# Three dead pieces of memory join the raw places four units sooner, x tiles are split during the wait for the maximum, and the last turn stands two down products from the end

## The chip, the cores and the metric

The kernel runs on one Trainium2 chip, on 8 cores at once. The metric is the device time in microseconds of the slowest core, as a median over runs.

## The reference, cut to what matters

One layer of a streaming encoder works on 512 prompt tokens and 32 tokens of a running stream, with 1024 features:

```
h  = rmsnorm(x, g_mix)
qa, ka, va, qb, kb, vb, rb, a1, ga, gb = split(h @ w_in)
oa = sliding window attention with sinks and distance penalty (16 query heads, 4 key heads)
ob = gated linear attention (4 heads, decay from a1 @ w_a2)
x  = x + (sigmoid(ga) * oa + sigmoid(gb) * rmsnorm(ob) * silu(rb)) @ w_out
x  = x + (silu(h2 @ w_gate) * (h2 @ w_up)) @ w_down,   h2 = rmsnorm(x, g_ffn), width 2816
```

It returns the new x of both sequences, the new keys and values, and the states of the linear attention.

## The kernel before

Each core owns 64 prompt tokens and 4 tokens of the stream, 68 rows, and reads all the weights for them. Every float32 operand is split into a high part (rounded, by ScalarE) and a low part (the rest, by DVE), and each product is three matmuls: high x high, high x low, low x high (`three`, L426 to L428).

The weights come as 128 units in a fixed order. A unit is a tile of 128 x 1024 floats. For one unit, SyncE issues its DMA into a raw place (`load`, L373), ScalarE writes its high part into a ring of places (`high_parts`, L773), DVE writes its low part over the raw unit (`low_parts`, L1036), and TensorE multiplies with both and adds 1 to `unit_done`. The order is: 0 the low-rank gate, 1 to 4 keys of mixer B, 5 its values' columns, 6 to 9 its queries, 10 to 13 keys and values of mixer A, 14 to 21 its queries, 22 to 29 gate A, 30 to 37 the swish gate (RB), 38 to 45 gate B (GB), 46 to 53 values of mixer B (VB), 54 to 61 the output projection (OUT), 62 to 127 the feed-forward part (FF).

**Raw places.** `raw_places` writes down for each unit its place (`RAW_SLOT`) and how far `unit_done` must have come before SyncE may issue its DMA (`RAW_AFTER`, 0 where the place holds no unit before). SyncE goes through the units strictly in order, so a unit whose place isn't free holds up all behind it. There are eight regular places, w0 to w7. Others are tiles of the mixers that are dead at some time: two pieces of `glaq` (GLA, free once the scores of the linear attention are done, `att_done`; used once), `qAT`, `kv` (free once the attention's product with the values is done, `oa_done`), a piece of `big2` (used once), five pieces of the x tiles (OUT places, free once the product over tokens is done: `u_done` at its full count, 8), and two late ones. Here a unit of the last three kinds without an earlier user meets its wait in `load`:

```python
if RAW_SLOT[u] == S_GLA:
    sp.wait_ge(att_done, NT)
if RAW_SLOT[u] == S_KV and u >= U_VB and RAW_AFTER[u] == 0:
    sp.wait_ge(oa_done, 2)
    sp.wait_ge(side_out, 32)
if RAW_SLOT[u] == S_OUT and RAW_AFTER[u] == 0:
    sp.wait_ge(u_done, KC)
```

**The middle.** After the first half of RB, TensorE makes the scores of the attention (L560 to L567) and of the linear attention (L574 to L583), then the second half of RB and the first half of GB, turns the probabilities (L597 to L602), does the second half of GB, the product with the values (L613 to L618), and then the product over tokens: for each of 8 pieces of the features, the scores of the linear attention times the x tiles (`xk_hi`, `xk_lo`), which ends with `u_done`. It begins when all five x tiles are split. ScalarE copies x tiles 0 to 3 into `xk_hi` (L907), then does `gate(2)` (high parts up to unit 38 and a tanh, L893), then waits for DVE's maximum over the scores (`mx_ok`) and takes the exponentials (L912). After these both ScalarE and DVE go on with `high_parts(U_GB + 3)` and `low_parts(U_GB + 3)`, that is up to unit 40, and then split the scores of the linear attention (L921, L1269).

**The feed-forward part.** Its width is cut into 11 blocks of 256. `FF_ORDER` is the order of TensorE's steps: `gu i 0` and `gu i 1` (two units each: gate and up columns of block i), `turn i` (block i, gated by ScalarE L996 and DVE L1373, L1377, is transposed, L710, and split by ScalarE L1003 and DVE L1365) and `down i` (two units). ScalarE and DVE follow the same order, with high and low parts up to three units ahead. The end is the sum with x (L1390) and the DMA of y.

Of the kernel before, what the change touches and what calls it, by code (L numbers as in the profile page):

```python
# [66 lines left out]
NFF = D_FF // 256  # L67
UC = 1024
U_A1, U_KB, U_WV, U_QB, U_KV, U_QA, U_GA, U_RB, U_GB, U_VB, U_OUT, U_FF = 0, 1, 5, 6, 10, 14, 22, 30, 38, 46, 54, 62
# [2 lines left out]
OUT_ORDER = [(n, k) for k0 in (0, 4) for n in range(2) for k in (k0, k0 + 2)]  # L72
FF_ORDER = [("gu", 0, 0), ("gu", 1, 0), ("gu", 0, 1), ("gu", 1, 1), ("turn", 0), ("gu", 2, 0), ("down", 0), ("turn", 1),
            ("gu", 2, 1), ("down", 1)]
for _i in range(3, NFF):
    FF_ORDER += [("gu", _i, 0), ("turn", _i - 1), ("gu", _i, 1), ("down", _i - 1)]
FF_ORDER += [("turn", NFF - 1), ("down", NFF - 1)]
FF_UNITS = [_item for _item in FF_ORDER if _item[0] != "turn"]
U_OF = {_item: U_FF + 2 * _n for _n, _item in enumerate(FF_UNITS)}
N_UNITS = U_FF + 2 * len(FF_UNITS)  # L80
# [34 lines left out]
S_GLA, S_QAT, S_KV, S_BIG = RAW, RAW + 2, RAW + 3, RAW + 4  # L115
# [5 lines left out]
def raw_places():  # L121

    until = {S_KV: U_KV + 4, S_WORK: U_QA + 4, S_KAT: U_QA + 8, S_QAT: U_GA + 8}
    slots, after = [], []
    free = [(s, 0) for s in (*range(RAW), S_KV, S_WORK, S_KAT, S_QAT)]
    for u in range(U_VB):  # L130
        while u >= until.get(free[0][0], N_UNITS):
            free.pop(0)
        s, n = free.pop(0)
        slots.append(s)
        after.append(n)
        free.append((s, u + 1))
    free = [(s, n) for s, n in free if s < RAW]
    free = [(s, 0) for s in (S_GLA, S_GLA + 1, S_QAT)] + free
    free += [(S_KV, 0), (S_BIG, 0)] + [(S_OUT + i, 0) for i in range(EARLY_RAW)]
    once = (S_GLA, S_GLA + 1, S_BIG)  # L140
    for u in range(U_VB, N_UNITS):
        s, n = free.pop(0)
        slots.append(s)
        after.append(n)
        if s not in once:
            free.append((s, u + 1))
        if u == U_OUT + 12:
            free = [(S_LATE + i, U_OUT) for i in range(RAW_X - EARLY_RAW)] + free
    return slots, after


RAW_SLOT, RAW_AFTER = raw_places()
# [14 lines left out]
def layer_program(nc, x_tok, x_t, w_a1, w_units, w_a2, cols, rows, gffn, sections, consts, cache_kt, cache_v, state,  # L167
                  state_half, y, new_k, new_v, new_state_p, new_state_s):
    with ExitStack() as ctx:
# [97 lines left out]
        def xk_hi(j):  # L267
            if j < 2:
                return xb_hi[:, j * D:(j + 1) * D]
            if j < 4:  # L270
                return xb_lo[:, (j - 2) * D:(j - 1) * D]
            return work_r[0:NTOK[4], D:2 * D]
# [69 lines left out]
        def raw_part(u):  # L342
            return raw_slot[RAW_SLOT[u]][:, 0:unit_cols(u)]
# [4 lines left out]
        def high_part(u):  # L348
            return hi_slot[HI_SLOT[u]][:, 0:unit_cols(u)]
# [9 lines left out]
        @block.sync  # L359
        def _(sp):  # L360
            def load(end):

                for u in range(at[0], end):
                    if RAW_SLOT[u] == S_GLA:
                        sp.wait_ge(att_done, NT)
                    if RAW_SLOT[u] == S_KV and u >= U_VB and RAW_AFTER[u] == 0:
                        sp.wait_ge(oa_done, 2)
                        sp.wait_ge(side_out, 32)
                    if RAW_SLOT[u] == S_OUT and RAW_AFTER[u] == 0:
                        sp.wait_ge(u_done, KC)  # L370
                    if RAW_AFTER[u] > 0:
                        sp.wait_ge(unit_done, RAW_AFTER[u])
                    sp.dma_start(raw_part(u), w_a1 if u == U_A1 else w_units[u - 1]).then_inc(unit_in[RAW_SLOT[u]], 16)  # L373
                at[0] = end

            at = [0]
            sp.dma_start(col[:, :], cols).then_inc(col_in, 16)
            for i in range(2):
                c = slice(i * KC // 2 * TH, (i + 1) * KC // 2 * TH)
                sp.dma_start(xa_raw[:, c], x_t[0, :, c]).then_inc(xt_in[i], 16)  # L380
                load(U_KB)
            load(U_WV)
            sp.dma_start(wa2[:, :], w_a2).then_inc(wa2_in, 16)
            sp.dma_start(xb_raw[:, :], x_t[1]).then_inc(xt_in[2], 16)
            for i in range(2):
                sp.dma_start(xk_raw[:, 2 * i:2 * i + 2, :],
                             x_tok[2 * i * P:(2 * i + 2) * P].rearrange("(j p) d -> p j d", p=P)).then_inc(xk_in[i], 16)
            sp.dma_start(xk_raw[0:NTOK[4], 4, :], x_tok[4 * P:T]).then_inc(xk_in[2], 16)
            sp.dma_start(cst[:, :], consts).then_inc(cst_in, 16)
            load(N_UNITS)  # L390
            for i, (a, b) in enumerate(Y_PARTS):
                sp.wait_ge(y_ok, i + 1)
                sp.dma_start(y[0:OWN, a:b], y_sb[0:OWN, a:b]).then_inc(y_out, 16)
            sp.wait_ge(y_out, 16 * 2 * len(Y_PARTS))
# [356 lines left out]
        def _(act):  # L751
# [8 lines left out]
            def high_parts(end):  # L760

                for u in range(at[0], end):
                    s = RAW_SLOT[u]
                    act.wait_ge(unit_in[s], 16 * RAW_SLOT[0:u + 1].count(s))
                    if u == U_OUT:
                        act.wait_ge(u_done, KC)
                    if HI_AFTER[u] > 0:
                        act.wait_ge(unit_done, HI_AFTER[u])
                    if u == U_A1:
                        act.activation(stack, raw_a1.unsqueeze(2).broadcast_to([P, KC, 5, RANK]), ACT.Copy)\  # L770
                            .then_inc(hi_ready, 1)
                    else:
                        act.activation(high_part(u), raw_part(u), ACT.Copy).then_inc(hi_ready, 1)  # L773
                at[0] = max(at[0], end)
# [108 lines left out]
            def gate(i):  # L883

                high_parts(U_GA + 4 * i + 4 + (LOOK if i < 5 else 3))
                act.wait_ge(unit_done, U_GA + 4 * i + 4)
                if i >= 4:
                    act.wait_ge(gate_ok, i - 1)
                if i < 2:
                    act.activation(g_swa[:, i * 512:(i + 1) * 512], ps[0:ROWS, MAIN[i], :], ACT.Tanh, scale=rhalf)\  # L890
                        .then_inc(gate_ok, 1)
                else:
                    act.activation(th[0:ROWS, i % 2, 0:512], ps[0:ROWS, MAIN[i % 2], :], ACT.Tanh, scale=rhalf)\  # L893
                        .then_inc(gate_th, 1)
# [8 lines left out]
                ins = act.activation(by_head(qAT8, 8), src[:, :, ROWS - 8:ROWS], ACT.Copy, scale=g_q)  # L903
            ins.then_inc(qat_ok, 1)

            for j in range(4):
                act.activation(xk_hi(j), xk_raw[:, j, :], ACT.Copy).then_inc(xkhi_ok, 1)  # L907
            gate(2)

            act.wait_ge(mx_ok, 1)  # L910
            for p in range(PAIRS):
                act.activation(Pp[:, p, :], Pp[:, p, :], ACT.Exp, bias=nm[:, p:p + 1], accum_out=se[:, p:p + 1])  # L912
            act.activation(Ps, Ps, ACT.Exp, bias=nm[:, 8:9], accum_out=se[:, 8:9])
            act.activation(es, es, ACT.Exp).then_inc(p_ok, 1)
            high_parts(U_GB + 3)

            by_h = lambda t: t.rearrange("p (h n) -> p h n", h=HEADS_B)
            for j in range(1, NT):
# [100 lines left out]
        def _(dve):  # L1019
# [8 lines left out]
            def low_parts(end):  # L1028

                for u in range(at[0], end):  # L1030
                    dve.wait_ge(hi_ready, u + 1)
                    if u == U_A1:
                        dve.tensor_tensor(stack[:, :, 1, :], raw_a1, stack[:, :, 0, :].bitcast(F32), ALU.subtract)\  # L1033
                            .then_inc(lo_ready, 1)
                    else:
                        dve.tensor_tensor(low_part(u), raw_part(u), high_part(u).bitcast(F32), ALU.subtract)\  # L1036
                            .then_inc(lo_ready, 1)
                at[0] = max(at[0], end)
# [171 lines left out]
            def gate(i):  # L1210
                n = i % 2
                c = slice(n * 512, (n + 1) * 512)
                t = th[0:ROWS, n, 0:512]
                dve.wait_ge(gate_th, i - 1)
                if i < 4:

                    link(dve.scalar_tensor_tensor(out=g_gla[:, c], in0=t, scalar=1.0, in1=ps[0:ROWS, MAIN[n], :],
                                                  op0=ALU.add, op1=ALU.mult))
                    dve.scalar_tensor_tensor(out=halves(g_gla[:, c]), in0=halves(g_gla[:, c]), scalar=rquart,
                                             in1=rowv(R_GOB, DV, ROWS).unsqueeze(1).broadcast_to([ROWS, 2, DV]),  # L1220
                                             op0=ALU.mult, op1=ALU.mult).then_inc(gate_ok, 1)
                else:
                    dve.scalar_tensor_tensor(out=g_gla[:, c], in0=t, scalar=1.0, in1=g_gla[:, c], op0=ALU.add,
                                             op1=ALU.mult).then_inc(gate_ok, 1)
# [37 lines left out]
            link(dve.tensor_tensor(se, se, es, ALU.add))  # L1262
            link(dve.tensor_scalar(se, se, 2.0, None, ALU.mult))
            dve.reciprocal(se, se).then_inc(se_ok, 1)
            low_parts(U_GB + 3)
            for j in range(1, NT):
                n = NTOK[j]
                dve.wait_ge(atthi_ok, j)
# [271 lines left out]
```

## Time and profile before

| what | value |
|---|---|
| median of 3 runs | 283.65 us (lowest 283.37) |
| the profiled execution | 283.12 us |
| its span on the slowest core | 281.2 us |
| the other cores' spans | from 280.0 us |
| TensorE busy | 259.4 us (92%) |
| DVE busy | 231.8 us (82%) |
| ScalarE busy | 206.1 us (73%) |
| moved by DMA | 74.91 MB, mean 266 GB/s |

The profiled execution's span runs from the first to the last instruction of the slowest core; 1.9 us of its time lie around it. The shares are averages over stages with different limits.

### The profile page before, as it was taken

To read this page: it belongs to the slowest core of one execution; us is meant where nothing else is said; L and a number is where in the kernel's file an instruction comes from. 1 tells how busy PE (TensorE), PEld (TensorE's weight loads), DVE (VectorE), ACT (ScalarE), POOL (GpSimd) and SP (SyncE) were. 2 spreads that over 40 slices of the span, in tenths; PEclk is the share of its full clock that TensorE was granted. 3 is DMA by queue.
4 is the path that set the end of the run, shared out by engine and by line. 5 is a ranking of instruction groups with operands and counts; after the bars stand their busy time and mean duration, and the time that the engine had idled before them with its cause. 6 is when DMAs were issued, how large, how long until landed. Compare 5 with 4: busy or idle time off the path is not lost.

```text
span 281.2 us, 4076 instructions; the slowest of 8 cores (280.0 to 281.2 us)
## 1 busy us (share of the span) xinstructions
PE 259.4 (92%) x1470; PEld 187.1 (67%) x1470; DVE 231.8 (82%) x352; ACT 206.1 (73%) x331; POOL 11.6 (4%) x25
## 2 busy tenths in 40 slices
PE   0399999999999899989999999999999999999994
PEld 0389899767555578557888995655566566666552
DVE  2576738995999969999927579999999999999992
ACT  1757579989898895999326369678777877787950
POOL 0004000000000100000114000010000000000000
PEclk9999999999999999999999999999999999999999
DMA  6999997856598993699970999999999999999901
GB/s 124 320 331 339 323 347 227 236 153 211 177 269 245 329 305 123 186 304 321 350 207 5 219 334 309 329 345 337 338 327 327 315 323 338 340 348 331 306 11 42
DMA packets 21244, 74.91 MB, mean 266 GB/s; under 512 B 2878, under 2 KB 3168, under 8 KB 21096
## 3 DMA queue, kind: packets, MB, share of 16 engines
q1 hardware_dynamic: 20080, 71.91, 80.1%
q0 software_dynamic: 1120, 2.72, 3.1%
q8 instruction: 12, 0.20, 0.3%
q14 instruction: 8, 0.07, 0.1%
q10 hardware_dynamic: 24, 0.02, 0.0%
HBM read 73.94 MB, written 0.55 MB: 265 GB/s over the span
## 4 chain that ended last, share of the span: by engine, by line
PE 57%; DVE 25%; DMA 7%; ACT 5%; SPq 3%; issue 2%; DVEq 0%; ACTq 0%
PE ps L426 18%; PE ps L427 17%; PE ps L428 17%; DVE w_lo L1036 10%; DMA xk_raw<-x_tok 7%; SPq L373 2%; ACT glaq L848 1%; ACT work L912 1%; DVE work L1235 1%; DVE xa_lo L1036 1%; DVE kp_lo L1036 1%; DVE qAT_lo L1036 1%; DVE big L1146 1%; DVE big L1170 1%; DVE sm L1244 1%
## 5 line engine op out<-in xcount | busy, mean ns | idle before, releaser
L1036 DVE TENSOR_TENSOR w_lo<-w_raw,w_hi 128x1024 fp32r<-128x1024 f32 x66 | 77.9, 1217 | 11.0 <-ACT w_hi L773 7.3
L773 ACT ACTIVATE w_hi<-w_raw 128x1024 fp32r<-128x1024 f32 x66 | 66.5, 1050 | 5.0 <-PE ps L428 2.8
L426 PE MATMUL ps<-w_hi,xa_hi 128*68 128x512 f32 (+2 forms) x120 | 44.7, 373 | 3.9 <-DVE w_lo L1036 3.1
L428 PE MATMUL ps<-w_hi,xa_lo 128*68 128x512 f32 (+2 forms) x120 | 43.5, 363 | 0.0
L426 PE MATMUL ps<-w_hi,glaq_r 128*68 128x512 f32 x96 | 38.1, 397 | 1.4 <-DVE glaq_r L1365 0.7
L428 PE MATMUL ps<-w_hi,glaq_r 128*68 128x512 f32 x96 | 37.7, 393 | 0.0
L427 PE MATMUL ps<-w_lo,xa_hi 128*68 128x512 f32 (+2 forms) x92 | 33.9, 369 | 0.0
L427 PE MATMUL ps<-w_lo,glaq_r 128*68 128x512 f32 x70 | 27.5, 393 | 0.0
L426 PEld LDWEIGHTS ps<-w_hi,xa_hi 128*68 128x68 f32 (+1 forms) x120 | 17.2, 143 | 13.6 <-DVE w_lo L1036 4.9
L428 PEld LDWEIGHTS ps<-w_hi,xa_lo 128*68 128x68 f32 (+1 forms) x120 | 17.1, 143 | 7.6
L426 PEld LDWEIGHTS ps<-w_hi,glaq_r 128*68 128x68 f32 x96 | 13.3, 138 | 10.7 <-issue 1.6
L428 PEld LDWEIGHTS ps<-w_hi,glaq_r 128*68 128x68 f32 x96 | 13.2, 138 | 8.9
L427 PEld LDWEIGHTS ps<-w_lo,xa_hi 128*68 128x68 f32 (+1 forms) x92 | 13.0, 141 | 5.5
L458 PE MATMUL ps<-xa_hi,w_hi 128*80 128x272 f32 x8 | 3.5, 439 | 11.7 <-DVE w_hi L1033 11.7
L427 PEld LDWEIGHTS ps<-w_lo,glaq_r 128*68 128x68 f32 x70 | 9.7, 138 | 5.6
L1003 ACT ACTIVATE glaq_r<-ps 128x136 fp32r<-128x136 f32 x11 | 3.1, 283 | 13.9 <-PE ps L710 13.9
L426 PE MATMUL ps<-xa_hi,w_hi 128*128 128x272 f32 x40 | 12.1, 302 | 0.5 <-DVE w_lo L1036 0.5
L1036 DVE TENSOR_TENSOR xk_lo<-xk_raw,w_hi 128x1024 fp32r<-128x1024 f32 x10 | 11.8, 1217 | 0.5 <-ACT w_hi L773 0.5
L428 PE MATMUL ps<-xa_hi,w_lo 128*128 128x272 f32 x40 | 11.8, 296 | 0.0
L427 PE MATMUL ps<-xa_lo,w_hi 128*128 128x272 f32 x40 | 11.8, 296 | 0.0
L426 PE MATMUL ps<-xb_hi,w_hi 128*128 128x272 f32 x40 | 11.7, 292 | 0.0
L428 PE MATMUL ps<-xb_hi,w_lo 128*128 128x272 f32 x40 | 11.6, 289 | 0.0
(327 smaller groups left out, 628.9 us busy)
## 6 DMA issues: line engine op xcount, KB each, us to landing
w_raw<-w_units SPq DMA_DIRECT2D x79, 512.0 KB, 9.4
xk_raw<-w_units SPq DMA_DIRECT2D x13, 512.0 KB, 10.2
xb_raw<-w_units SPq DMA_DIRECT2D x8, 512.0 KB, 10.8
xa_raw<-w_units SPq DMA_DIRECT2D x8, 512.0 KB, 10.5
qAT<-w_units SPq DMA_DIRECT2D x7, 512.0 KB, 9.7
kv<-w_units SPq DMA_DIRECT2D x6, 512.0 KB, 12.1
xk_raw<-x_tok SPq DMA_DIRECT2D x2, 1024.0 KB, 17.8
xa_raw<-x_t SPq DMA_DIRECT2D x2, 544.0 KB, 7.7
```

The source lines that it names most:

```text
L373: sp.dma_start(raw_part(u), w_a1 if u == U_A1 else w_units[u - 1]).then_inc(unit_in[RAW_SLOT[u]], 16)
L426: pe.matmul(out, left[0], right[0], start=first, stop=False)
L427: pe.matmul(out, left[0], right[1], start=False, stop=False)
L428: return pe.matmul(out, left[1], right[0], start=False, stop=last)
L458: mm = pe.matmul(ps[0:STACK, a, 0:TH], w, x, start=k == 0 and i == 0, stop=k == KC - 1 and i == 1)
L773: act.activation(high_part(u), raw_part(u), ACT.Copy).then_inc(hi_ready, 1)
L848: ins = act.activation(Kh[:, h, b, 0:n], G[:, h, 0:n], ACT.Exp, scale=-1.0 / TAU, bias=Rs[:, h, b:b + 1])
L912: act.activation(Pp[:, p, :], Pp[:, p, :], ACT.Exp, bias=nm[:, p:p + 1], accum_out=se[:, p:p + 1])
L1003: act.activation(mid_hi[:, i % 2, :, :].rearrange("p c n -> p (c n)"), ps[:, MT_BANK[i % 2], 0:2 * ROWS], ACT.Copy).then_inc(midhi_ok, 1)
L1036: dve.tensor_tensor(low_part(u), raw_part(u), high_part(u).bitcast(F32), ALU.subtract)\
L1146: ins = dve.tensor_tensor_scan(Kt[:, h, a + 1:b], la[:, h, a:b - 1], keep[:, c + 1:c + b - a], 0.0, ALU.add, ALU.mult)
L1170: dve.tensor_tensor(Kt[:, :, S0:T], Kt[:, :, S0:T], kT[:, :, S0:T], ALU.mult)
```

## The change

It makes three edits, and what follows from them in the tables.

- The raw places of the second kind are handed out from unit 42 on (`U_GB + 4`) in place of unit 46 (`U_VB`).
- ScalarE's four x copies go behind `gate(2)`, and both split one unit more (41) before the scores of the linear attention.
- In `FF_ORDER` the last `turn` stands ahead of `down 9`, and `down 8` behind `gu 10 1`; before, the order ended `down 9`, `turn 10`, `down 10`. The units in memory follow the new order.

The places that come out of `raw_places`, with the count of `unit_done` (done) or the semaphore that SyncE waits for:

| units | before | after |
|---|---|---|
| 42, 43 | w4, w5; done 35, 36 | both GLA; `att_done` |
| 44 | w6; done 37 | qAT; nothing more |
| 45 | w7; done 38 | w4; done 35 |
| 46, 47 | both GLA; `att_done` | w5, w6; done 36, 37 |
| 48 | qAT; nothing more | w7; done 38 |
| 49 to 52 | w0 to w3; done 39 to 42 | the same |
| 53, 54 | w4, w5; done 43, 44 | kv, big2; `oa_done` |
| 55, 56 | w6, w7; done 45, 46 | OUT 0, 1; `u_done` |
| 57, 58 | kv, big2; `oa_done` | OUT 2, 3; `u_done` |
| 59 | OUT 0; `u_done` | OUT 4; `u_done` |
| 60, 61 | OUT 1, 2; `u_done` | qAT, w4; done 45, 46 |
| 62, 63 | OUT 3, 4; `u_done` | w5, w6; done 47, 48 |
| 64 | qAT; done 49 | w7; done 49 |

From 78 on each unit waits for the same count as before, in another place.

```diff
-for _i in range(3, NFF):
+for _i in range(3, NFF - 1):
     FF_ORDER += [("gu", _i, 0), ("turn", _i - 1), ("gu", _i, 1), ("down", _i - 1)]
-FF_ORDER += [("turn", NFF - 1), ("down", NFF - 1)]
+FF_ORDER.pop()
+FF_ORDER += [("gu", NFF - 1, 0), ("turn", NFF - 2), ("gu", NFF - 1, 1), ("down", NFF - 3), ("turn", NFF - 1),
+             ("down", NFF - 2), ("down", NFF - 1)]
...
-    for u in range(U_VB):
+    for u in range(U_GB + 4):
...
-    for u in range(U_VB, N_UNITS):
+    for u in range(U_GB + 4, N_UNITS):
...
-                    if RAW_SLOT[u] == S_KV and u >= U_VB and RAW_AFTER[u] == 0:
+                    if RAW_SLOT[u] == S_KV and u >= U_GB + 4 and RAW_AFTER[u] == 0:
...
+            gate(2)
             for j in range(4):
                 act.activation(xk_hi(j), xk_raw[:, j, :], ACT.Copy).then_inc(xkhi_ok, 1)
-            gate(2)
...
-            high_parts(U_GB + 3)
+            high_parts(U_GB + 4)
...
-            low_parts(U_GB + 3)
+            low_parts(U_GB + 4)
```

## Rows read from the trace of the kernel before

**Rows 1.** The page: its first line, and GB/s in 40 slices of 7.03 us.

```profile
span 281.2 us, 4076 instructions; the slowest of 8 cores (280.0 to 281.2 us)
...
GB/s 124 320 331 339 323 347 227 236 153 211 177 269 245 329 305 123 186 304 321 350 207 5 219 334 309 329 345 337 338 327 327 315 323 338 340 348 331 306 11 42
```

**Rows 2.** Stretches: length, busy us (PE, PEld, DVE, ACT, POOL), clock, DMA share, GB/s.

```profile
103.40:136.20 32.80, 31.51 (x226) 23.47 (x225) 32.26 (x48) 27.20 (x54) 0.52 (x1) 1.00 0.78 245
141.00:147.30 6.30, 6.30 (x46) 5.48 (x44) 1.50 (x3) 1.22 (x3) 0.54 (x1) 1.00 0.77 212
147.30:153.90 6.60, 6.60 (x46) 5.78 (x47) 4.70 (x6) 4.33 (x7) 3.70 (x8) 1.00 0.04 5
158.00:164.00 6.00, 6.00 (x50) 5.70 (x49) 4.19 (x10) 4.44 (x10) 0.00 (x0) 1.00 0.98 253
164.00:170.00 6.00, 6.00 (x47) 5.19 (x46) 4.82 (x10) 3.43 (x10) 0.00 (x0) 1.00 1.02 369
220.00:250.00 30.00, 30.00 (x136) 18.12 (x135) 28.40 (x34) 23.42 (x29) 0.00 (x0) 1.00 1.01 332
```

**Rows 3.** Waits of SyncE's queue: us in total, times, longest.

```profile
SPq L373 <- PE ps L428: 174.1, 100, 16.6
```

**Rows 4.** SyncE's issues in order of time: start, us, into which tile, how many.

```profile
127.88 4.46 SPq L373 DMA_DIRECT2D w_raw<-w_units  x4
...
136.82 0.43 SPq L373 DMA_DIRECT2D big<-w_units  x1
...
153.87 1.27 SPq L373 DMA_DIRECT2D xk_raw<-w_units  x3
```

**Rows 5.** Single issues of units 59, 124 and 127, each with its time to landing.

```profile
L373 SPq DMA_DIRECT2D xk_raw<-w_units x1: 327/327/327, 153.9 to 153.9; - x1
...
DMA to landing us min/median/max: 4.9/4.9/4.9
...
L373 SPq DMA_DIRECT2D w_raw<-w_units x1: 327/327/327, 248.7 to 248.7; - x1
...
DMA to landing us min/median/max: 15.8/15.8/15.8
...
L373 SPq DMA_DIRECT2D xk_raw<-w_units x1: 328/328/328, 253.0 to 253.0; - x1
...
DMA to landing us min/median/max: 15.6/15.6/15.6
```

**Rows 6.** Order of time, 102 to 137 us: start, us, engine; in brackets idle before.

```profile
102.14 2.01 ACT L907 ACTIVATE xb_lo<-xk_raw 128x1024 fp32r<-128x1024 f32 x2
...
111.89 0.49 ACT L912 ACTIVATE work<-work,sm 128x224 f32<-128x224 f32 x1 [3.39 <-DVE sm L1248]
...
121.62 2.34 DVE L1036 TENSOR_TENSOR w_lo<-w_raw,w_hi 128x1024 fp32r<-128x1024 f32 x2
...
122.88 0.45 PE L426 MATMUL ps<-w_hi,xa_hi 128*68 128x512 f32 x1 [1.29 <-DVE w_lo L1036]
...
134.95 1.21 DVE L1283 TENSOR_TENSOR xk_lo<-xk_raw,work_r 32x1024 fp32r<-32x1024 f32 x1
...
136.30 0.36 PE L426 MATMUL ps<-big_r,xb_hi 128*128 128x272 f32 x1
```

**Rows 7.** Order of time, from 271 us to the last product.

```profile
271.63 1.05 ACT L773 ACTIVATE w_hi<-xk_raw 128x1024 fp32r<-128x1024 f32 x1
...
272.01 0.41 DVE L1373 SCALAR_TENSOR_TENSOR big<-big,ps 68x256 f32<-68x256 f32 x1
...
272.85 1.22 DVE L1036 TENSOR_TENSOR xk_lo<-xk_raw,w_hi 128x1024 fp32r<-128x1024 f32 x1
...
274.14 0.28 ACT L1003 ACTIVATE glaq_r<-ps 128x136 fp32r<-128x136 f32 x1 [1.47 <-PE ps L710]
274.46 0.30 DVE L1365 TENSOR_TENSOR glaq_r<-ps,glaq_r 128x136 fp32r<-128x136 f32 x1 [0.39 <-ACT glaq_r L1003]
...
274.81 0.46 PE L426 MATMUL ps<-w_hi,glaq_r 128*68 128x512 f32 x1 [0.71 <-DVE glaq_r L1365]
```

## The prediction

> **What bounds the kernel now.** I read the page's first line and its row of GB/s first, then a table of stretches, then the queue that issues the weights, and last the three compute engines around the two places that the change touches. The span is 281.2 us [rows 1]. In its last third the GB/s row holds 306 to 348, after one slice of 7 us with 5 GB/s. The reader should keep this hole in mind.
>
> The table of stretches says why [rows 2]. Between 220 and 250 us TensorE is busy 30.00 of 30.00 us, with 136 matmuls. Six units are 36 matmuls and two transposes, so TensorE takes 30.00 x 38 / 136 = 8.38 us for six, 1.40 us a unit. In the same stretch the DMA engines are busy all the time (share 1.01) and bring 332 GB/s. A unit is 128 x 1024 floats, 524,288 bytes, so one costs 1.58 us. TensorE eats faster than DMA delivers, and yet it doesn't starve: it lives on units that were fetched ahead. The landings show the stock shrinking: the first unit after the hole (59) lands 4.9 us after its issue, at 158.8; unit 124 takes 15.8 us, to 264.5; the last one, 127, takes 15.6 us, to 268.6 [rows 5]. From 59 to 127 that is 109.8 us for 68 units, 1.61 us each. So from 154 us on two things run side by side, a stream of units at 1.6 us and a TensorE at 1.4 us, and the stream wins the race by a small margin only. ScalarE begins the high part of 127 at 271.6, 3.0 us after it landed, and TensorE begins the last product at 274.81, 0.74 us after the low part of 127 could be ready (272.85 + 1.22) [rows 7]. The stream's margin at the end is 3.0 + 0.7 = 3.8 us (unrounded 3.06 + 0.74).
>
> The hole is one wait. SyncE issues unit 58 at 136.8, then waits 16.6 us for TensorE and issues 59 at 153.9 [rows 3, 4]: unit 59 is the first with an OUT place, and that needs `u_done` at its full count. 58 and all before it had landed by about 147.3, since from there to 153.9 DMA moves 5 GB/s [rows 2].
>
> **Part 1, the places.** The number of places doesn't change, nor does what the OUT places wait for. What changes is the unit that stands at that wait. Before, the four places w4 to w7 are used for units 42 to 45, come free as these are consumed, and take 53 to 56, issued from 127.9 to 132.3 [rows 4]; K/V and big2 take 57 and 58. After the change 42 to 44 go to the GLA and qAT places, 45 to 48 go to w4 to w7, and 49 to 52 to w0 to w3 as before; K/V and big2 take 53 and 54, and 55 is the first OUT unit. SyncE is one queue in order, so 55 to 59, and 60 and 61 behind them, stand at `u_done`. Meanwhile four places hold nothing: both GLA places (used once, consumed with 42 and 43), qAT and w4. At 154 us the stock is units up to 54 in place of up to 58: four units less.
>
> What it brings in the middle: 42 to 48 no longer wait for units that were three or four later in the order, and land sooner. But TensorE's stall there, that of part 2, is ended by DVE, not by a landing. I take nothing.
>
> What it costs at the end: four more units in a stream that never pauses. From the mean over the stream, 4 x 1.61 = 6.4 us; from the stretch at 332 GB/s 6.3; the nearest rows that bound it are 369 GB/s (4 x 1.42 = 5.7) and 253 GB/s (4 x 2.07 = 8.3) [rows 2]. I take 6.4, since it is the stream's own mean over the part that it lengthens. The stream cannot make this up by issuing sooner: with share 1.01 it is the transfers, not the places, that set its pace.
>
> Here a page of the Trainium skill speaks the other way. The HBM Reference, section Specifications (TRN2), gives an effective 358 GB/s per core; by that a unit would be an estimated 1.46 us, four units 5.9 us, and the stream would end in time (rival 1 below). The trace does not agree: eight cores at once get 332 GB/s with the DMA engines always busy.
>
> **Part 2, the order on ScalarE and DVE.** The four x copies (two rows of 2.01 us) go behind the four high parts and the tanh of gate 2. All of it stands ahead of the same wait, the 3.39 us in which ScalarE waits for DVE's maximum, to 111.89 [rows 6]. The work ahead of that wait is the same in sum. If the high parts find their units not landed and start no sooner than now, the tanh ends at 108.5 as now, the copies end at 108.5 + 4.0 = 112.5, and the exponentials are 0.6 us late; if they start at once, nothing is late. I take 0: the range is 0 to 0.6.
>
> One more unit (41) is split before the attention scores are. This removes a stall: TensorE waits 1.29 us, to 122.88, for the low part of 41, which DVE now makes after the attention parts, from 121.62 [rows 6]. After the change that low part is ready near 121 and TensorE doesn't stop. But the gain has nowhere to go. From 103.4 to 136.2 DVE is busy 32.26 of 32.80 us [rows 2], and its last piece there, the fifth x low part, ends at 134.95 + 1.21 = 136.16. The product over tokens, which begins at 136.30, waits for exactly that [rows 6]. The change reorders DVE's work and takes none away, so of 1.3 us at most 136.30 - 136.16 = 0.14 us arrive; I take 0.1. `u_done` and with it the stream then start 0.1 us sooner.
>
> **Part 3, the end.** Now TensorE ends the product `down` 9, turns block 10, and stands still for 0.71 us until ScalarE (0.28) and DVE (0.30) have split the turned block [rows 7]. With the turn two products earlier this gap is covered: 0.7 us, where TensorE sets the end.
>
> **The sum.** The last unit lands 6.4 - 0.1 = 6.3 us later, at 274.9. Margin 3.8, so the last product starts 2.5 us later by that unit alone. DVE's queue gives a little more. Unit 124 lands at 264.5 + 6.3 = 270.8; its high part takes 1.05 us, to 271.9. Then DVE does, in order: low part 124 (1.22, to 273.1), the gating of block 10 (0.84 from its start to that of the next, to 273.9), low parts 125 and 126 at 1.12 each (two take 2.34), the split of the turned block (0.30), low part 127 (1.22), to 277.7 [rows 6, 7]. The last product starts there in place of 274.81: +2.9 us. What TensorE saves in parts 2 and 3 is spent waiting for these units. What follows the last product is unchanged. The profiled execution took 283.12 us (its span 281.2 and 1.9 around it), so it would take 286.0; the median of the runs shown lies 0.5 above it, at 283.65, so I forecast 286.5.
>
> **Rivals.**
> 1. The stream catches up (not slower). If from 154 us on the transfers run faster once seven units instead of five are queued at once, the end belongs to TensorE again: -0.1 and -0.7, 282.8. It decides where unit 127 lands by 271.6 (268.6 + 3.8 - 0.8): 72 intervals after a first landing at 158.7 leave 1.57 us each, 334 GB/s. For it: one stretch of 6 us at 369 GB/s. Against: 1.61 over the whole stream, 332 GB/s in 30 us of full DMA share [rows 2, 5]. The figure of the Trainium skill's HBM Reference, cited above, would lead here.
> 2. The stall at 121 us pays. If the product over tokens is not held by DVE but starts 1.3 us sooner, so does the stream, and the end moves by 2.9 - 1.2 = 1.7: 285.3. Against: DVE's 32.26 of 32.80 us.
> 3. The added units cost more than the mean. Eight cores leave the same wait at once and ask for seven units each; at 253 GB/s, which the stretch from 158 to 164 now shows, four units are 8.3 us and the end moves by 2.9 + 8.3 - 6.4 = 4.8: 288.4.
> 4. The places do nothing, because the wait for `u_done` is no longer where the stream stops. The order written down speaks against it, so it has hardly a chance; only 0.8 us of gain would be left, as in 1.
>
> **How the numbers follow.** Forecast 0.66, rival 1 with 4 0.17, rival 2 0.08, rival 3 0.09. The forecast's own range is 285.3 to 287.6: one per cent of the stream's pace is 1.2 us, and 0 to 0.6 comes from ScalarE. Taking in rivals 1 to 3, since the forecast alone is not enough for 8 in 10, gives 282.8 to 288.6. About 2% is what a measurement of this kernel can tell from no change: faster than 278.0 needs a gain that nothing here offers (0.02), slower than 289.3 needs more than rival 3 (0.05); 0.93 lie between.
>
> **What would show it.** In the trace after: the hole in the DMA row longer, beginning near 141 in place of 147; the first issue into an OUT place near 153.8 being unit 55; the landing of the last unit near 274.9; TensorE waiting for low parts in the last 30 us, where from 220 to 250 it now never stops, and DVE and ScalarE waiting for DMA; the stall at 121 gone and a new one of about 1 us ahead of the token product at 136; no gap between the last turn and its product other than the low part. The forecast is wrong if the last unit lands before 271.6, or if the token product starts before 135.5.

## The result and the profile after

The changed kernel takes 289.94 us (median of four runs, 289.23 to 290.37) against 283.51 for the kernel before (median of four runs beside it). The ratio is 1.021, with a 95% interval of 1.0187 to 1.0233. I had forecast 286.5 and a range of 282.8 to 288.6: the direction was right, the size was not. Some executions are disturbed, with one or more cores at a lower clock; the ratios and "comparable runs" here leave them out (among the four runs of before one is such, with 312.55 us; the other three have a median of 283.37, and against that alone the ratio would be 1.0232).

The page of the kernel after (slowest core, number 6): first line, GB/s in 40 slices of 7.2 us, shares of the chain that ended last, and the two groups that split the weights.

```profile
span 288.4 us, 4076 instructions; the slowest of 8 cores (283.7 to 288.4 us)
...
GB/s 158 307 322 332 306 336 211 240 162 182 227 277 240 264 326 73 291 314 231 178 29 33 293 291 339 340 337 314 316 310 321 352 330 336 332 302 326 337 132 39
...
DVE 32%; PE 31%; DMA 23%; ACT 6%; SPq 4%; issue 3%; DVEq 0%; ACTq 0%
...
L1038 DVE TENSOR_TENSOR w_lo<-w_raw,w_hi 128x1024 fp32r<-128x1024 f32 x63 | 75.0, 1218 | 14.1 <-ACT w_hi L775 14.0
L775 ACT ACTIVATE w_hi<-w_raw 128x1024 fp32r<-128x1024 f32 x63 | 64.3, 1051 | 13.5 <-DMA w_raw<-w_units 12.8
```

The page of the kernel before has these shares, and this line for ScalarE's high parts:

```profile
PE 57%; DVE 25%; DMA 7%; ACT 5%; SPq 3%; issue 2%; DVEq 0%; ACTq 0%
...
L773 ACT ACTIVATE w_hi<-w_raw 128x1024 fp32r<-128x1024 f32 x66 | 66.5, 1050 | 5.0 <-PE ps L428 2.8
```

The hole in the GB/s row now has two slices (29 and 33) where it had one slice of 5 [rows 1]. TensorE's share of the chain falls from 57% to 31% and that of DMA rises from 7% to 23%. ScalarE's high parts now wait 12.8 us for transfers, where they waited 5.0 us in all and mostly for TensorE, and DVE's low parts wait 14.0 us for ScalarE. The first line says the most: the spans go from 283.7 to 288.4 us, 4.7 us apart, where the eight cores of before lay within 1.2 us.

The middle, on core 3, the core of all rows of before (start, us, engine and line; in brackets idle before): the x copies, the exponentials, the low parts around unit 41, TensorE's one other wait there, the last x low part, and the product over tokens.

```profile
105.54 1.99 ACT L910 ACTIVATE xb_hi<-xk_raw 128x1024 fp32r<-128x1024 f32 x2
107.43 1.99 ACT L910 ACTIVATE xb_lo<-xk_raw 128x1024 fp32r<-128x1024 f32 x2
111.69 0.48 ACT L914 ACTIVATE work<-work,sm 128x224 f32<-128x224 f32 x1 [2.26 <-DVE sm L1250]
...
117.10 3.50 DVE L1038 TENSOR_TENSOR w_lo<-w_raw,w_hi 128x1024 fp32r<-128x1024 f32 x3 [0.23 <-ACT w_hi L775]
...
125.20 0.45 PE L428 MATMUL ps<-w_hi,xa_hi 128*68 128x512 f32 x1 [0.50 <-DVE gates L1221]
...
134.75 1.21 DVE L1285 TENSOR_TENSOR xk_lo<-xk_raw,work_r 32x1024 fp32r<-32x1024 f32 x1
...
136.10 0.36 PE L428 MATMUL ps<-big_r,xb_hi 128*128 128x272 f32 x1 [0.71 <-DVE xk_lo L1285]
```

The copies now end at 109.4 and the exponentials begin at 111.69 (111.89 before [rows 6]), so they cost nothing. TensorE's stall of 1.29 us at 121 [rows 6] is gone, and nearly all of it comes back further on: 0.50 us at 125.20, where it waits for DVE's work on the gates, and 0.71 us at 136.10, where it waits for DVE's last x low part. That one ends at 135.96 (136.16 before), and the product begins 0.20 us sooner.

SyncE's queue on core 3 (its longest wait; then issues in order of time) and the stretches of [rows 2] on the same core.

```profile
SPq L375 <- PE ps L430: 157.9, 92, 17.4
```

```profile
135.79 0.43 SPq L375 DMA_DIRECT2D big<-w_units  x1
153.66 1.27 SPq L375 DMA_DIRECT2D xk_raw<-w_units  x3
```

```profile
141.00:147.30 6.30, 6.30 (x45) 5.48 (x44) 1.50 (x3) 1.20 (x4) 4.00 (x8) 1.00 0.08 18
...
158.00:164.00 6.00, 6.00 (x50) 5.69 (x49) 4.40 (x10) 4.50 (x10) 0.00 (x0) 1.00 0.97 274
164.00:170.00 6.00, 6.00 (x47) 5.12 (x45) 4.83 (x10) 3.43 (x10) 0.00 (x0) 1.00 1.02 305
220.00:250.00 30.00, 30.00 (x136) 18.12 (x135) 27.68 (x33) 22.50 (x28) 0.00 (x0) 1.00 1.01 335
```

Unit 54, into big2, is the last issue ahead of the wait; unit 55 leaves at 153.66, where 59 left at 153.87 [rows 4]. Between 141.0 and 147.3 the DMA engines move 18 GB/s where they moved 212 [rows 2]: units 55 to 58, of which the last had landed by about 147.3 in the kernel before, are now asked for only after the wait. After the wait 274 and 305 GB/s follow, where 253 and 369 stood: 290 against 311 over the twelve microseconds.

The end of the slowest core, from its chain of waits (start, us, what). The first row is the transfer of unit 124, from issue to landing.

```profile
256.28 18.81 DMA xk_raw<-w_units
...
275.11 1.07 ACT w_hi L775
...
276.21 0.40 DVE xk_lo L1038
276.60 0.75 issue
277.35 0.42 DVE big L1375
...
277.80 0.48 DVE big L1379
278.28 1.13 DVE xk_lo L1038
279.41 1.14 DVE xb_lo L1038
280.55 0.21 DVE glaq_r L1367
280.75 1.14 DVE xb_lo L1038
281.90 0.14 issue
282.03 0.42 PE ps L428
```

This is the queue on DVE that the prediction wrote out, piece by piece (the low part of 124 is the 0.40 us at 276.21 and the 0.75 us behind it): high part of 124, low part, gating of block 10, low parts of 125 and 126, the split of the turned block, the low part of 127, the last product. From the landing of 124 to the last product I had 6.9 us; here it is 282.03 - 275.09 = 6.94. But on this core 124 lands at 275.1, not at 270.8, and that is the miss.

### The profile page after: what moved, and what is told of

It is laid out like the page before. It is cut to its first block, busy times and chain, and to the rows that moved or that the text cites. A ratio compares the mean times of both kernels' runs of the same rounds, so it can differ in the third digit from the quotient of the medians.

```text
span 288.4 us, 4076 instructions; the slowest of 8 cores (283.7 to 288.4 us)
## 1 busy us (share of the span) xinstructions
PE 262.4 (91%) x1470; PEld 186.5 (65%) x1470; DVE 233.1 (81%) x352; ACT 208.1 (72%) x331; POOL 11.7 (4%) x25
## 4 chain that ended last, share of the span: by engine, by line
DVE 32%; PE 31%; DMA 23%; ACT 6%; SPq 4%; issue 3%; DVEq 0%; ACTq 0%
DMA xk_raw<-w_units 13%; PE ps L428 11%; DVE w_lo L1038 9%; DMA w_raw<-w_units 9%; PE ps L429 9%; PE ps L430 9%; DVE xk_lo L1285 2%; SPq L375 2%; DVE big L1148 2%; DVE xk_lo L1038 1%; ACT w_hi L775 1%; DVE xb_lo L1038 1%; DVE qAT_lo L1038 1%; ACT glaq L850 1%; ACT work L914 1%
## 5 line engine op out<-in xcount | busy, mean ns | idle before, releaser
L1038 DVE TENSOR_TENSOR w_lo<-w_raw,w_hi 128x1024 fp32r<-128x1024 f32 x63 | 75.0, 1218 | 14.1 <-ACT w_hi L775 14.0
L775 ACT ACTIVATE w_hi<-w_raw 128x1024 fp32r<-128x1024 f32 x63 | 64.3, 1051 | 13.5 <-DMA w_raw<-w_units 12.8
L429 PE MATMUL ps<-w_lo,glaq_r 128*68 128x512 f32 x64 | 25.2, 393 | 0.0
L1038 DVE TENSOR_TENSOR xk_lo<-xk_raw,w_hi 128x1024 fp32r<-128x1024 f32 x11 | 13.2, 1218 | 1.3 <-ACT w_hi L775 1.3
L775 ACT ACTIVATE w_hi<-xk_raw 128x1024 fp32r<-128x1024 f32 x11 | 11.4, 1052 | 1.4 <-DMA xk_raw<-w_units 1.4
L429 PE MATMUL ps<-xk_lo,glaq_r 128*68 128x512 f32 x30 | 11.8, 393 | 0.0
L429 PEld LDWEIGHTS ps<-w_lo,glaq_r 128*68 128x68 f32 x64 | 8.9, 138 | 4.5
```

The source lines that it names most:

```text
L429: pe.matmul(out, left[0], right[1], start=False, stop=False)
```

## The experiments

The forecast's theory was: four more units after the wait lengthen the stream by 6.3 us, and a margin swallows 3.8 us of that. Three rivals were tested against it: the loss isn't the stream at all; the added units cost some 2 us each, since they are fetched in the slow first microseconds after the wait (rival 3); and the margin isn't what I read.

**One part alone.** First the new orders with the old places, then the new places with the old orders.

```diff
-    for u in range(U_GB + 4):
+    for u in range(U_VB):
...
-    for u in range(U_GB + 4, N_UNITS):
+    for u in range(U_VB, N_UNITS):
...
-                    if RAW_SLOT[u] == S_KV and u >= U_GB + 4 and RAW_AFTER[u] == 0:
+                    if RAW_SLOT[u] == S_KV and u >= U_VB and RAW_AFTER[u] == 0:
```

> The changed kernel with the raw places of before (the dead pieces join at unit 46 again); the order on ScalarE and DVE and the turn two products from the end stay. Theory S (the stream of units from 154 us on sets the end of the changed kernel, because four units fewer lie ready when the hole begins): the loss is gone, the first unit after the hole is 59 again, and TensorE keeps 0.1 + 0.7 us: 282.7, that is 0.8 below the kernel before. Rival W (the new order costs time on ScalarE or DVE): the time stays at 286 or more. Rival L (one half each): 286.

Measured: 0.9983 of before (0.9964 to 1.0001). Unit 127 lands at 270.6, meant over the cores.

The reverse takes the kernel before and puts `U_GB + 4` into the same three lines.

> The kernel before with only the places changed (the dead pieces join at unit 42). Theory S: the whole loss, 289.9 as the changed kernel or up to 0.5 more, since what the other two parts save on TensorE was spent waiting anyway; last unit lands near 276 on the mean of the cores. Rival W: 283.5, no change. Rival L: 286.

Measured: 1.0221 (1.0191 to 1.0251). Unit 127 lands at 276.8 in the mean. The whole loss is the places. Parts 2 and 3 are worth about half a microsecond with the old places (0.17% of 284; the interval goes from 0 to 1.0 us), and with the new ones 1.0221 against 1.021 is a difference within the intervals.

**Half the step.** The kernel after with the places joined two units sooner than before, in place of four: `U_GB + 6` in the three lines; the first OUT unit is 57.

> The changed kernel with the dead pieces joining at unit 44, two units sooner than before in place of four. By the order of places unit 57 is then the first behind the hole: two units fewer lie ready, not four. Theory S with 1.6 us a unit: the last landing 3.2 us later than before, within the margin of 3.4 on the mean core, so 283 to 284. Theory S with the 2.0 us a unit of the first units after the hole: 4 us later, 284.5 to 286. Rival W or a fixed cost of using the new places: 289 to 290, as with four.

Measured: 1.0109 (1.0078 to 1.014), 287.33 us at the lowest. Half the units cost half the loss. None of the three expectations came out: with a margin of 3.8 us, two units (3.2 us) should have cost next to nothing. This was the first sign against the margin.

**The same waits, fewer bytes.** The kernel after, with only half of the columns of eight units in the middle of the stream fetched and split (its products use what the places held, so the output is not the reference's).

```diff
-            return KC * RANK if u == U_A1 else UC
+            return KC * RANK if u == U_A1 else UC // 2 if u in range(78, 94, 2) else UC
...
-                    sp.dma_start(raw_part(u), w_a1 if u == U_A1 else w_units[u - 1]).then_inc(unit_in[RAW_SLOT[u]], 16)
+                    sp.dma_start(raw_part(u), w_a1 if u == U_A1 else w_units[u - 1][:, 0:unit_cols(u)]).then_inc(unit_in[RAW_SLOT[u]], 16)
```

> The changed kernel, but eight feed-forward units (78, 80, ... 92) are fetched and split only in their first half; the other half keeps old data. So four units' bytes fewer flow after the hole, with the same places, waits and matmuls; ScalarE and DVE save about 0.5 us on each of the eight. Theory S: the last unit lands 6.4 us sooner than in the changed kernel, TensorE sets the end again, 283 to 284. Rival (waits for places, not bytes, or the order of work): 289 to 290, no change.

Measured: 0.9985 (0.9964 to 1.0007); unit 127 lands at 271.3 in the mean, 5.1 us sooner than in the kernel after. Every wait of the changed kernel is there, and the loss is gone with the bytes of four units. The edit also takes some 0.5 us from ScalarE and from DVE at each of the eight units, and the time alone doesn't tell that from the bytes. But in the kernel after, ScalarE begins the high part of 127 within 0.05 us of its landing on all eight cores, so there it is the landing, and not the work ahead of it, that sets the end. It is the length of the stream, and no wait for a place, that costs the time.

**More stock.** If the stock at 154 us is what counts, more of it should help. Four ways of adding to it: the place S_KAT (dead once the attention scores are made) behind K/V and big2, on the new orders with the old places; qAT and the first of w4 to w7 for units 55 and 56, ahead of the OUT places, on the kernel after; and S_KAT and S_WORK together, on the new orders with the old places and on the kernel before alone.

```diff
-    free += [(S_KV, 0), (S_BIG, 0)] + [(S_OUT + i, 0) for i in range(EARLY_RAW)]
+    free += [(S_KV, 0), (S_BIG, 0), (S_KAT, 0)] + [(S_OUT + i, 0) for i in range(EARLY_RAW)]
```

> The version with the places of before and the new order, plus one more raw place: the piece of memory that held the turned keys, dead once the product with the values is done, is used behind K/V and big2, so one unit more (up to 59) lies ready when the hole begins. Theory S: in the version without it the stream reached ScalarE with no slack on half the cores (0.02 us); one unit more ready gives 1.6 to 2.0 us, slack returns on all cores, and TensorE keeps its 0.8 us: ratio 0.997. Rival (stock does not matter once it is as before, the rest of 0.3 is TensorE's): the same as without it, 0.998 and slack still near 0.

```diff
     for u in range(U_GB + 4, N_UNITS):
+        if u == U_OUT:
+            free = free[EARLY_RAW:EARLY_RAW + 2] + free[0:EARLY_RAW] + free[EARLY_RAW + 2:]
```

> The changed kernel with one thing put right in its table of places: the two places that come free in the middle and then stand idle (qAT and w4) are handed to units 55 and 56, ahead of the OUT places, so that two units fewer than before lie ready, not four; the pieces still join four units sooner. Theory S (what counts is how many units lie ready at the hole): the same as the version that joins two units sooner, ratio 1.011. Rival (the early use of the dead pieces or the waits in the middle cost by themselves): as the changed kernel, 1.021.

```diff
-    free += [(S_KV, 0), (S_BIG, 0)] + [(S_OUT + i, 0) for i in range(EARLY_RAW)]
+    free += [(S_KV, 0), (S_BIG, 0), (S_KAT, 0), (S_WORK, 0)] + [(S_OUT + i, 0) for i in range(EARLY_RAW)]
...
-        g_ffn, x_own, y_sb = work[0:ROWS, 0:D], big2[0:ROWS, D:2 * D], big2[0:ROWS, D:2 * D]
+        g_ffn, x_own, y_sb = work[0:ROWS, D:2 * D], big2[0:ROWS, D:2 * D], big2[0:ROWS, D:2 * D]
```

(and POOL fetches `g_ffn` after `u_done`, since its old place now holds a unit.)

> The version with the places of before and the new order, plus two more places (the turned keys' memory and the first half of the probabilities' memory; g_ffn is therefore loaded later and elsewhere). Units up to 60 lie ready. Theory S: TensorE sets the end on every core, 0.8 us below before, ratio 0.997, with slack between landing and high part of 2 us or more on every core. Rival (the other work of part 2 and 3 has no value): ratio 1.000.

> The kernel before with only those two more places, the old order on ScalarE and DVE and the old end. Theory S with the margin that I read from core 3 (3.8 us): nothing, ratio 1.000, since TensorE already sets the end. If instead some cores of the kernel before are already held by the stream in some runs, so that the margin of the slowest core is near 0: ratio 0.997 to 0.999. Against the version with both, this also tells what the new order is worth when the stream is out of the way: 0.8 us if parts 2 and 3 bring what TensorE's rows say.

Measured: the stock to 59 gives 0.9968 (0.994 to 0.9997), lowest 282.76. The idle places of the kernel after, a stock to 56, give 1.0059 (1.0016 to 1.0102): two units back win half or more of the loss, and 127 lands at 273.7 in the mean, as with the half step (273.6). The stock to 60 on the old orders gives 0.9996 (0.9964 to 1.0028). By its expectation that speaks for the margin of 3.8 us (1.000) and not for none (0.997 to 0.999), but the interval holds both. The stock to 60 on the new orders had one comparable run only, 283.05, and was timed again:

> The version with two more places ahead of the wait and the changed orders, timed again, since its first timing gave too few comparable runs. If the end belongs to TensorE on every core, only the later orders act: 282.6 to 283.6, ratio 0.995 to 0.999. If the stream still sets the end on the slowest core in most executions, two units of stock more than before are worth up to 3 us there: ratio under 0.994.

Measured: 0.9985 (0.9969 to 1.0001). In these three versions stock beyond 58 buys next to nothing, and 0.997, forecast for the stock to 59, is the right number without its reason: slack (the least gap between a landing and its high part) was to return on all cores, and it is still 0.02 us on four cores there, and on two to four with the stocks to 60. Unit 127 lands at 269.9 to 270.4 in the mean, against 270.6 with a stock to 58 on the new orders and 270.5 on the old (below). The trace of the last run shows why, on core 7: SyncE's issues after the wait, and a stretch behind them (length, busy us of PE, PEld, DVE, ACT and POOL, clock, DMA share, GB/s).

```profile
160.29 0.33 SPq L375 DMA_DIRECT2D qAT<-w_units  x1
167.50 1.16 SPq L375 DMA_DIRECT2D xa_raw<-w_units  x2
```

```profile
167.00:170.00 3.00, 3.00 (x26) 2.53 (x25) 1.97 (x3) 1.75 (x8) 0.00 (x0) 1.00 0.69 229
```

The issues behind that into qAT in the third profile of the kernel before (below), core 3:

```profile
160.33 4.69 SPq L373 DMA_DIRECT2D w_raw<-w_units  x2
166.82 0.81 SPq L373 DMA_DIRECT2D xa_raw<-w_units  x2
```

The order of places takes back what the stock gains. In both kernels units 67 and 68 go to the two late places, which need `unit_done` at 54. With the stock to 58, units 65 and 66 have taken w0 and w1 (done 50 and 51) ahead of them. With the stock to 60, unit 66 takes qAT and 67 stands at a late place from 160.6 to 167.5, while w0 and w1 come free behind it (in this trace `unit_done` reaches 50 at 160.98, 51 at 165.34 and 54 at 167.48). The DMA share then falls to 0.69, and the two units gained are lost again. More stock with w0 to w3 ahead of the late places was not tried.

**The margin.** By now two theories stood for the size. M: the margin that I read belongs to one core of one execution, since the stream's pace moves by 1 or 2% between executions. F: the margin repeats, and the added units cost 2.1 us each at the front of the stream (from the first profiles alone: the landing of 127, meant over the eight cores, went from 268.0 to 276.4, 8.4 us for four units). Both kernels were profiled again, without an edit.

> The kernel before, unchanged, profiled a second time, to see how far its margin at the end repeats. Theory M (the margin was read from one core of one execution, and the pace of the stream moves by 1 or 2% from one execution to the next): the landing of unit 127, meant over the cores, is 269 to 271 (268.0 in the first profile), the least gap between a landing and its high part falls to 0.02 us on some cores (0.77 to 2.86 in the first), and the span stays at 280 to 282, since TensorE still sets it. Theory F (the margin repeats, and it is the four added units that cost 2.1 us each, since they are fetched in the slow first microseconds after the common wait): 267.5 to 268.6 again and no core with a gap under 0.5.

> The kernel before, unchanged, profiled a third time. Theory M: the mean landing of unit 127 differs by 1 us or more between the three profiles of one and the same kernel, and the core that lands last is not the same in all. Theory F: all three within 0.6 us of each other.

> The changed kernel, unchanged, profiled a second time on the chip of the second profile of before. Theory M: unit 127 lands, meant over the cores, 5.7 to 6.6 us later than in that second profile of before (four units at 1.6), so at 275 to 277.5. Theory F: 7.8 to 8.8 later, at 276 to 277. In both the slowest core is another than core 6, with a span of 286 to 289, and at least 1.5 us above the mean of the cores.

Measured: 283.85 and 284.22 us for before, 290.02 for after. The landings of unit 127, worked out from the traces of all eight cores:

| profile | stock to | mean landing of 127 | latest | spans, slowest | time |
|---|---|---|---|---|---|
| before, first | 58 | 268.0 | 268.7 | 281.2 | 283.12 |
| before, second | 58 | 270.3 | 272.1 | 282.0 | 283.85 |
| before, third | 58 | 270.7 | 272.6 | 282.4 | 284.22 |
| two units sooner | 56 | 273.6 | 276.3 | 285.9 | 287.80 |
| after, first | 54 | 276.4 | 278.8 | 288.4 | 290.36 |
| after, second | 54 | 276.3 | 278.6 | 288.1 | 290.02 |

M holds and F falls. The kernel before, unchanged, lands its last unit 2.3 and 2.7 us later in the mean than in the profile from which I predicted, and 3.4 and 3.9 later on its latest core. The least gap between a landing and its high part, 0.8 to 2.9 us on the eight cores of the first profile, is at most 0.03 us on four cores of the second and on six of the third. From the second and third profile of before to the two of after the mean moves by 276.4 - 270.5 = 5.9 us, 1.5 a unit, not 2.1. The slow first microseconds are there, but they aren't longer: the eight landings that follow that of the first OUT unit take 15.1 and 15.0 us in the second and third profile of before, 15.1 and 14.9 in those of after.

The third profile of before, core 3, read like the chain above:

```profile
248.85 20.00 DMA w_raw<-w_units
...
268.87 1.07 ACT w_hi L773
...
275.98 0.45 PE ps L426
```

and that profile's page, the first line and ScalarE's splits:

```profile
span 282.4 us, 4076 instructions; the slowest of 8 cores (279.9 to 282.4 us)
...
L773 ACT ACTIVATE w_hi<-w_raw 128x1024 fp32r<-128x1024 f32 x66 | 67.2, 1051 | 10.7 <-DMA w_raw<-w_units 7.8
```

Unit 124 lands at 268.85, 4.4 us later than in the first profile [rows 5], and the last product begins at 275.98, 1.17 later than at 274.81 [rows 7], behind the same kind of queue on DVE. ScalarE's splits wait 7.8 us for transfers, where in the first profile they waited 5.0 us in all and mostly for TensorE. In this execution the slowest core of the kernel before was at the stream's mercy already.

## Why the prediction missed

**What bounds the kernel: right.** After the hole a stream at full DMA share runs against a TensorE that is faster. The stretch of 30 us on core 3 has 335 GB/s at share 1.01, as [rows 2] had 332.

**Part 1, the places: right.** The first unit at the wait is 55, at 153.66; the hole begins near 141 on the core followed. The price of four units, taken as 6.3 after the 0.1 from part 2, measured 5.9 between repeated profiles of both kernels (6.3 with the places alone, 276.8 against 270.5), and 3.1 for two units. The end of 253 GB/s, 8.3 us, was not reached.

**Part 2: right.** The copies cost 0 and the product over tokens begins 0.20 us sooner (0.1 was forecast), held by DVE as expected; the new wait ahead of it is 0.71 us, where about 1 was forecast. Rival 2, 1.3 us, did not come.

**Part 3: right, as far as the runs can tell.** In the changed kernel nothing of it can be seen as a gain; with the old places it and part 2 together are worth about 0.5 us, between 0 and 1.0, where I had 0.8.

**The sum: this step failed, in its term "margin 3.8".** I took it as the kernel's. It was the margin of core 3 in one execution whose stream ran 2% faster than in the two profiles that followed: 110.4 us from the landing of 59 to that of 127 in the mean, against 112.2 and 112.8. The kernel after takes 112.4 and 112.5 us for as many units, counted from 55, so it is the first profile of before that stands alone. On the latest core of the third profile the margin is less than nothing: where TensorE set the end, in the first, the last product began at 274.81; here it begins at 275.98. Put that in place of the 3.8 and the same sum comes out: 275.98 + 6.3 = 282.3 for the last product on the slowest core; measured, 282.03. From 284.22, the third profile's time, the sum without a margin gives 290.5 or, with the measured 5.9, 290.1; from 283.85, the second's, 290.2 or 289.8; measured, 290.36 and 290.02. The queue on DVE was right (6.9 us, measured 6.94), though its 1.12 us for a low part doesn't follow from the row beside it, where two take 2.34; the measured ones are 1.13 and 1.14.

Two things hid this. The core that I followed, number 3, came out as forecast in the first profile after (last unit at 274.75, forecast 274.9; its span 283.7, which is 281.2 + 2.5): that was luck, as it happened to be the fastest core then, and in the second profile after it is the slowest.

```profile
core 0: 285.8 us, clock 0.994
core 1: 283.9 us, clock 1.000
core 2: 287.1 us, clock 1.000
core 3: 283.7 us, clock 1.000
core 4: 284.7 us, clock 0.999
core 5: 285.7 us, clock 1.000
core 6: 288.4 us, clock 1.000
core 7: 285.9 us, clock 1.000
```

And the time is that of the slowest core. Where TensorE sets the end, in the first profile of before, the cores end within 1.2 us; once the stream does, its unevenness shows in full, and the slowest is 2.7 us above the mean (288.4 against 285.7). Some of that is there before the stream starts: core 6 issues unit 55 at 155.3, 1.4 us after the mean of the eight, and in the second profile core 3 does so at 155.1, 1.5 us after the mean. On the latest core unit 127 lands 3.9 us after the forecast 274.9: 2.1 us are the pace (276.4 in the mean, against 268.0 + 6.3) and 1.8 the step from the core that I followed (0.6 above the mean before) to the worst (2.4 above it). My range took 1% of pace, 1.2 us, as the stream's scatter on one core; it should have held 2% (2.2 us over 68 units) and the step from a middling core to the worst of eight, 2.4 us (278.8 against 276.4).

**The rivals.** Rival 1 did not come: unit 127 lands at 274.8 at the earliest of the eight cores of the first profile after, and at 274.6 in the second, where it asked for 271.6. The Trainium skill's HBM Reference, section Specifications (TRN2), gives 358 GB/s for each core; the trace of after does not agree, with 328 to 340 on the eight cores between 220 and 250 us. Rival 3 gave 288.4, nearer to the result than my forecast, for a reason that did not hold: its price of 2.07 us a unit. Rival 4 fell with the wait seen at unit 55.

Not settled: why the stream was 2% faster in the first profile of before than in the other two. The runs beside it (283.00 to 283.65 us) were faster, too, than those of the same kernel beside the experiments, 284.2 in the median of the comparable runs. It may be the chip or chance; the kernel after, timed beside the faster ones, shows no such difference (289.94 and, later, 290.02).

## What to carry to other kernels

Where a transfer stream at full DMA share and an engine run a race, a margin read from one trace counts only as far as it exceeds the stream's scatter (here 2% of 110 us, more than half of the margin read). Price the scatter as a percentage of the stream's whole length, and read the margin on the core that lands last and not on the one that the page shows, before any of it is booked as cover. A prefetch stock counts at the moment when the fetching stops for a wait; places that join a ring must be judged by the unit that then stands at that wait, and by the order of the places behind it. And a chain that is right to 0.1 us from its first landing on is no help if that landing is taken from one lucky execution.

## What the runs showed of the hardware

The two cores of a pair share out the first microseconds after the wait unevenly, and the one with less mostly lands its last unit later. GB/s of cores 2 and 3, then 6 and 7, between 155 and 161 us (last column), first in the kernel after:

```profile
155.00:161.00 6.00, 6.00 (x50) 5.69 (x49) 2.97 (x4) 1.81 (x3) 0.00 (x0) 1.00 0.84 225
155.00:161.00 6.00, 6.00 (x50) 5.69 (x49) 3.27 (x4) 1.81 (x6) 0.00 (x0) 1.00 0.97 322
155.00:161.00 6.00, 6.00 (x51) 5.71 (x50) 2.95 (x4) 2.50 (x3) 0.00 (x0) 1.00 0.57 165
155.00:161.00 6.00, 6.00 (x50) 5.70 (x49) 2.97 (x4) 1.82 (x4) 0.00 (x0) 1.00 0.99 343
```

and in the third profile of before:

```profile
155.00:161.00 6.00, 6.00 (x50) 5.69 (x48) 3.41 (x4) 1.89 (x5) 0.00 (x0) 1.00 1.05 332
155.00:161.00 6.00, 6.00 (x50) 5.69 (x49) 2.97 (x4) 1.81 (x3) 0.00 (x0) 1.00 0.80 196
155.00:161.00 6.00, 6.00 (x51) 5.77 (x49) 2.95 (x4) 2.12 (x3) 0.00 (x0) 1.00 0.68 177
155.00:161.00 6.00, 6.00 (x50) 5.69 (x49) 2.90 (x5) 2.70 (x8) 0.00 (x0) 1.00 1.05 391
```

In each pair (0 and 1, 2 and 3, 4 and 5, 6 and 7) of the five profiles of before and after, the core with the lower figure here lands unit 127 later than its partner: 20 pairs of 20, by 0.1 to 2.8 us. In the nine profiles of the other versions it is 31 of 36. Which of the two it is changes from one execution to the next. The HBM Reference of the Trainium skill, Specifications (TRN2), says that the two cores of a domain share its bandwidth; the rows agree that what one core has less in these 6 us the other has more (225 and 322, then 332 and 196; the sums of the twenty pairs lie between 479 and 568), but they show no even share over them. In 19 of the 20 pairs the core with less had also issued its first unit after the wait later, by 0.2 to 2.0 us. A late start and a poor share come together, and which of them causes the late landing was not tried.
